# Products of ones in TensorE's waits at the attention heads of a three-layer kernel

### Which function is being tuned?

```python
# softmax attention, per head, 256 queries and keys of width 64
s_own = jnp.einsum('bhqd,bhjd->bhqj', qc, ko).astype(jnp.float32)
s_own = jnp.where(kpos[None, :] <= qpos[:, None], s_own, NEG_INF)
p = jax.nn.softmax(..., axis=-1)
o = jnp.einsum('bhqj,bhjd->bhqd', p_own, vo)
...
# stick-breaking attention, per head
z = jnp.einsum("bhtd,bhsd->bhts", q, k) * scale
log_1m = jnp.where(before, jax.nn.log_sigmoid(-z), 0.0)
after = lax.cumsum(log_1m, axis=3, reverse=True) - log_1m
a = jnp.where(before, jnp.exp(jax.nn.log_sigmoid(z) + after), 0.0)
o = jnp.einsum("bhts,bhsd->bhtd", a, v)
```

### Which lines change?

A new function issues n products of a tile of ones (128x128 weights, 256 columns) into PSUM bank 2, which nothing reads at these places. It is called with 4 ahead of the first softmax attention, with 2 after the scores of heads 1 and 2 of both softmax attentions, with 16 between the scores and the weights of the stick-breaking attention, and with 2 in each of its seven further steps. No wait is added or removed.

```diff
+    def keep_clock_pe(n, b, cols=T):
+
+        for _ in range(n):
+            nc.tensor.matmul(ps[:, b, 0:cols], ones[:, 0:P], ones[:, 0:cols], start=True, stop=True)
+
...
         def one(st):
             if st.s < n:
                 scores(st)
+            if st.s in (1, 2):
+                keep_clock_pe(2, 2)
             if 2 <= st.s <= n + 1:
                 turn(prev(st, 2))
             if st.s >= 3:
...
         scores, turn, values = head_stages_pe(pe, base, k, v, q)
         for j in range(n):
             scores(Step(j))
+        keep_clock_pe(16, 2)
         turn(Step(0))
 
         def one(st):
+            keep_clock_pe(2, 2)
             turn(st)
             values(prev(st))
 
...
             tokens_pe(pe, "qkv", 8, skip=16)
+            keep_clock_pe(4, 2)
             pe.wait_ge(tile_copied, 24)
             heads_pe(pe, HB["moba"], 16, lambda st: heads[:, st.lin(1, 16), :],
```

### What does the profiler show before the change?

How to read it: one execution, slowest core, us unless ns; L and a number is a source line. 1 busy time by engine, 2 the same in 40 slices (tenths; PEclk the granted TensorE clock), 3 DMA queues, 4 the chain that set the end, 5 groups by cost and what they waited for, 6 DMA issues and landing times.

```text
span 1981.2 us, 38549 instructions
## 1 busy us (share of the span) xinstructions
PE 1860.4 (94%) x13816; PEld 1745.7 (88%) x13816; DVE 1385.6 (70%) x2424; ACT 875.2 (44%) x1318; POOL 19.7 (1%) x40
## 2 busy tenths in 40 slices
PE   7989998999899979988779989999999999999998
PEld 6989998988899979977679979999999978887886
DVE  5677887844688854437676658997777778886665
ACT  4344344443434435365344445455444434444444
POOL 0000000000000000000100000000000000000000
PEclk8999999966999989977899999999999999999999
DMA  5536554420555525330026644555454445555554
GB/s 195 187 120 190 179 179 130 160 75 28 185 181 179 181 85 177 132 96 1 1 65 201 201 130 135 163 172 187 162 169 163 165 149 171 175 174 172 193 194 139
DMA packets 80419, 294.20 MB, mean 148 GB/s; under 512 B 8976, under 2 KB 9136, under 8 KB 79968
## 3 DMA queue, kind: packets, MB, share of 16 engines
q1 hardware_dynamic: 79632, 289.96, 45.1%
q0 software_dynamic: 720, 3.32, 0.4%
HBM read 292.20 MB, written 1.05 MB: 148 GB/s over the span
## 4 chain that ended last, share of the span: by engine, by line
PE 81%; DVE 13%; ACT 4%; issue 1%; DMA 0%; SPq 0%; DVEq 0%; ACTq 0%
PE ps L481 18%; PE ps L430 17%; PE ps L431 17%; PE ps L432 17%; DVE m L404 3%; PE ps L436 3%; PE ps L1550 2%; DVE m L1453 1%; PE ps L809 1%; DVE m L573 1%; DVE m L1449 1%; PE ps L808 1%; DVE m L1457 1%; ACT m L392 1%; DVE m L568 1%
## 5 line engine op out<-in xcount | busy, mean ns | idle before, releaser
L430 PE MATMUL ps<-m,m 128*128 128x256 f32 x3312 | 958.2, 289 | 53.9 <-DVE m L581 33.1
L431 PE MATMUL ps<-m,m 128*128 128x256 f32 x3312 | 947.3, 286 | 0.0
L432 PE MATMUL ps<-m,m 128*128 128x256 f32 x3312 | 946.5, 286 | 0.0
L404 DVE TENSOR_TENSOR m<-m,m 128x1024 fp32r<-128x1024 f32 x546 | 663.4, 1223 | 381.7 <-ACT m L392 380.2
L430 PEld LDWEIGHTS ps<-m,m 128*128 128x128 f32 x3312 | 645.7, 195 | 63.0 <-issue 45.7
L392 ACT ACTIVATE m<-m 128x1024 fp32r<-128x1024 f32 x546 | 573.7, 1051 | 237.9 <-PE ps L432 236.0
L431 PEld LDWEIGHTS ps<-m,m 128*128 128x128 f32 x3312 | 645.7, 195 | 0.6 <-issue 0.2
L432 PEld LDWEIGHTS ps<-m,m 128*128 128x128 f32 x3312 | 645.4, 195 | 0.0
L481 PE MATMUL ps<-m,m 128*128 128x512 f32 x1536 | 360.1, 394 | 2.0 <-DVE m L1648 2.0
L481 PEld LDWEIGHTS ps<-m,m 128*128 128x128 f32 x1536 | 287.1, 189 | 61.8 <-issue 2.1
L1609 ACT ACTIVATE m<-m 128x256 fp32r (+1 forms) x128 | 53.4, 418 | 204.0 <-PE ps L481 196.1
(11 more groups left out here) (210 smaller groups left out, 1208.8 us busy)
## 6 DMA issues: line engine op xcount, KB each, us to landing
m<-stream SPq DMA_DIRECT2D x546, 512.0 KB, 3.4
m<-alibi_t POOLq DMA_DIRECT2D x1, 1536.0 KB, 10.4
m<-con SPq DMA_DIRECT2D x1, 1353.0 KB, 10.5
m<-xT SPq DMA_DIRECT2D x1, 1024.0 KB, 5.0
y<-m SPq DMA_DIRECT2D x4, 256.0 KB, 2.5
m<-wcmpk POOLq DMA_DIRECT2D x1, 512.0 KB, 5.0
m<-wcmpv POOLq DMA_DIRECT2D x1, 512.0 KB, 5.4
m<-fin POOLq DMA_DIRECT2D x1, 512.0 KB, 5.1
```

Of the source, the lines that this page charges most:

```text
L404: nc.vector.tensor_tensor(w_lo[:, r, :], raw[:, r, :], w_hi[:, r, :].bitcast(F32), ALU.subtract)\
L430: nc.tensor.matmul(out, lhs[0], rhs[0], start=start, stop=False, **kw)
L431: nc.tensor.matmul(out, lhs[0], rhs[1], start=False, stop=False, **kw)
L432: return nc.tensor.matmul(out, lhs[1], rhs[0], start=False, stop=stop, **kw)
```

### How long did it take before?

| what | value |
|---|---|
| timed runs, median (lowest to highest of 3) | 2015.49 us (2014.78 to 2016.21) |
| profiled execution, its own time | 1983.04 us |
| profiled execution, span | 1981.2 us |
| TensorE matmuls busy (PE) | 1860.4 us, 94% of the span |
| VectorE busy (DVE) | 1385.6 us, 70% |
| ScalarE busy (ACT) | 875.2 us, 44% |
| granted TensorE clock, mean | 0.95 |

### What did the forecast say?

The prediction took TensorE, paced by its granted clock, to bound the kernel where the change acts. It summed 27.1 - 3 - 2 - 1 = 21 us saved, 2015.5 - 21 = 1994 us, and predicted 1993 us, range 1961 to 2002 us.

### What happened to the run time?

Change in run time: -1.5%.

| | before | after |
|---|---|---|
| timed, median (lowest to highest of 10) | 2015.32 us (1982.66 to 2018.19) | 1952.87 us (1951.71 to 1953.57) |
| profiled execution, span | 1981.2 us | 1950.9 us |
| granted TensorE clock, mean | 0.95 | 0.972 |

The kernel before has two levels: three of its ten runs lie at 1983 us and seven at 2015 to 2018 us, with none between, and the ratio of 0.9848 (95% interval 0.9834 to 0.9863) compares the changed kernel with the lower level alone. So the change is worth 30 us against the lower level and 62 us against the median. The changed kernel has one level.

What follows compares the result with a forecast made beforehand.

Steps and rivals of the forecast that it cites:

- the sixteen ahead of the stick-breaking weights: Before the stick-breaking weights: cover a wait of 8.44 us, start at half clock, charged 2 us.
- the first attention at full clock: First softmax attention: if the clock holds as in the second, 62.1 us becomes 34.9 us, giving back 27.1 us.
- the short waits at the first heads: First heads of the first softmax attention: the clock falls right after a few short waits, which the change fills.
- The wait of 0.68 us ahead of the first turning: First softmax attention, before the first turning of weights: given as an example of the short waits preceding the clock's fall.
- the twelve products around the two softmax attentions: Both softmax attentions: 6.4 us of products of ones, half estimated to hide in waits, charged 3 us.
- the fourteen in the stick-breaking steps: Between the stick-breaking heads: 7.4 us of products, about cancelled by waits on VectorE and half clock, charged 1 us.
- the sum, 21 us: Whole kernel: 27.1 us gained at the first attention less charges of 3, 2 and 1 us, 21 us saved.
- the timed median, 2015.5 us: Whole kernel: the starting time from which 21 us was subtracted, giving 1994 us.
- the second attention at half clock: Second softmax attention: possibly slow in timed runs, 32 us above the profiled execution; mending it might save some 27 us more.

### Why the prediction came out as it did

**The main cause.** The kernel before has two levels of time, 1983 us and 2014 to 2018 us. At its lower level, the one that was profiled, TensorE's granted clock falls from 1.00 to 0.50 (2.4 to 1.2 GHz) at the first heads of the first softmax attention and stays there for 61 us, while the engine is busy for 20.00 of every 20 us. In the changed kernel it stays at 1.00. From the first turning of weights to the last product the attention takes 35.8 us where it took 62.1 us. That is 26.3 of the 30 us that separate the changed kernel (1952.87 us) from the lower level of the kernel before (1983 us). With the products at the first attention alone the kernel's lower level was 1951 to 1956 us and the attention took 35.8 us; with all products except those it took 1980.62 us. Four products of 256 columns ahead of the attention are enough there (1952.74 us with the products after heads 1 and 2 left out). Eight products of 16 columns in their place, with the same engine time, the same start of the heads and the same waits, are not (1980.79 us).

**Where the other 32 us come from.** The kernel before lay at 1983 us in 8 and at 2014 to 2018 us in 22 of 30 runs, in 11 and 8 of 19 others and in 3 and 6 of 9 more, so the share of each level varies. With products at the first attention alone there were again two levels, six runs each; with all the products of the third layer and none at the first attention there was one, 1979.4 to 1981.6 us, in all twelve runs. With the first attention's eight and the sixteen ahead of the stick-breaking weights, but none in the steps behind them, all twelve runs lay at 1982 to 1988 us, 30 us above the changed kernel, and the profile shows the second attention at a clock of 0.50 and 62.8 us long where the changed kernel takes 34.6 us. So the upper level arises at the stick-breaking heads and the second softmax attention. The kernel with all 42 products at 16 columns had all four runs at 2020 to 2023 us, and its profile shows both attentions at a clock of 0.50, the second 991.77 - 929.44 = 62.3 us long, at a mean clock of 0.931 like the upper level. No execution of the kernel before at its upper level was profiled, so that it is the same there is inferred from these runs, not seen. The slow attention accounts for 27 of the 32 us. In the two profiled executions that show it, the part of the kernel behind it was also longer, by 1.5 us beside the kernel before and by 4.2 us beside the changed kernel. Where the rest of the 32 us lies is not shown.

**The prediction, step by step.**

- It said that the first attention at full clock takes what the second takes, and would give back 27.1 us. Right: 26.3 us.
- It said that the clock falls because of the short waits at the first heads, and holds when they are filled. Half right. The clock held when four wide products filled the wait of 0.75 us ahead of the attention. As the heads then started later, the wait of 1.19 us at the third head shrank to 0.28 us as well, so which of the two waits has to go is not shown. The wait of 0.68 us ahead of the first turning, the one that the prediction named, may stay, and the two products after each of heads 1 and 2 are superfluous there. It argued from engine waits alone, where the run with equal waits and narrow products shows that their length does not decide.
- It charged 3 us for the twelve products around the two softmax attentions, half of twelve times 0.53 us. Measured 1.35 + 1.1 = 2.4 us; one product took about 0.46 us at full clock (1.82 us for the four ahead of the first head).
- It charged 2 us for the sixteen ahead of the stick-breaking weights, since they start at half clock. They take 8.9 us in a wait of 8.44 us, and the first turning comes 0.45 us later.
- It charged 1 us for the fourteen in the stick-breaking steps. This is the term with the wrong sign: from the first turning to the first score of the next attention the time fell from 20.96 to 17.61 us, 3.35 us saved. The gain belongs to the fourteen and the sixteen together: with the fourteen alone the stretch took 20.5 us, with the sixteen alone 19.8 us. Before, TensorE ran most of its eight turnings there at half clock (about 1.6 us each instead of 0.9 us); now all of them run at full clock, and the products fit largely into its waits for the weights.
- So the sum, 21 us, is 9 us short of the 30 us against the lower level: the costs around the attentions were 0.6 us too high, those of the sixteen and the fourteen together 5.9 us, stretches that no product touches or that only vary gave 3.6 us, which is chance and not forecast, and the first attention gave 0.8 us less than forecast.
- It subtracted the sum from the timed median, 2015.5 us, though its rows came from an execution of 1983 us. This is the step that cost most. The difference of 32 us was noted, and the second attention at half clock named as its possible cause with 27 us more to gain, but this was left out of the sum. The runs bear it out, as far as they show: the kernel came out at 1952.87 us, 40 us below the 1993 us and 8 us below the low end of the range.

On the clock, the Trainium skill (TensorE: Matmul & The Clock Gate, Part 1) says: "the default state is throttled, and activity releases the throttle". The fall where work was missing, and its absence behind wide products, agree with that. The long stretch does not fit a reading by busy time: TensorE is recorded busy for 20.00 of 20 us at 0.50 and the clock does not come back for 61 us. A caveat in the same part of that page of the Trainium skill reports a clock stuck for 50 us or more, at a quarter, and calls the trace's clock events unreliable. This case has half and not a quarter, and here the record holds, since a turning takes 1.65 us at 0.50 and 0.93 us at 1.00, and that the fall isn't random shows in the narrow and the wide products, each with one outcome in all their runs.

### What carries over to other kernels?

When the profiled execution and the timed runs differ by a few per cent, look first for a stage whose clock can go either way, and forecast from the level that the timed runs are on. Beside the busy time of an engine read the granted clock and the count of instructions: the same heads had 20.00 us busy in 20 us at 74 and at 133 instructions. If TensorE's clock falls in short gaps at the start of a stretch of small matmuls, a few wide products into an unread bank can keep it for the whole stretch; but put them in every wait up to the next long stage, since sixteen at the start of the stick-breaking heads and none in the steps left the next attention at half clock in all twelve runs (1982.74 us).

### What did the runs show of the hardware that was not expected?

- The sixteen heads kept, nearly to their end, the clock that they had at the first turning, on the same work: 0.50 for 61 us or more without a gap, or 1.00 for 34.6 to 36.9 us with gaps of up to 0.75 us. In the kernel before the clock came back to 1.00 only at 475 us, with TensorE busy all the time, after the last scores had been issued at 468 us; with products in the third layer alone it was still at 0.50 at 479 us. What brings it back is not shown.
- Sixteen instructions of 16 columns, 1.85 us busy in the record, did not hold the clock; eight of 256 columns, 1.89 us busy, did. So the busy time in the profile does not tell whether the clock falls.
- More work at one place can lower the clock at a later one. With products only ahead of the stick-breaking weights, the second attention was at half clock in all runs; with none anywhere in the third layer, in six of twelve, as the times tell; with products of 256 columns in the steps, in none of 50 runs of six kernels.
